# Feed-forward input products as seven block products of sums, in a two-layer decoder step on one Trainium2 core

## The diff under test

Pairs 0 and 1 of a layer stay as they are. For the other 20, the 1024 input columns are cut into two halves (4 chunks each), the output into gate and up columns, the rows into two halves of 288. That is a product of 2 x 2 blocks, and it is made by Winograd's form of Strassen's rule: seven block products in the place of eight, four sums of weight blocks, four sums of stream blocks, seven additions of the products. A block product is 4 chunks x 3 part products = 12 matmuls of 288 columns. So a pair takes 84 such matmuls instead of 96.

- GpSimd makes the four sums of weights of each pair, in place in the ring, 128 x 512 each.
- ScalarE and VectorE split gate weights (1024 columns), part of the up weights (512), and the sums (2 x 1024), each into a buffer of its own with its own semaphores.
- VectorE makes the sums of the stream once a layer (GpSimd one of them), and the seven additions of each pair, 288 columns each; ScalarE copies the first product out of PSUM.
- The norm's factor multiplies the gate alone on VectorE; the up side's factor is applied once to the sum of the second half's outputs.
- `h` goes to HBM in 8 pieces at the start of each feed-forward part, and comes back at its end, since its SBUF holds the sums of the stream meanwhile.

Core of the diff:

```diff
+            def weight_sums(q):                                   # GpSimd
+                w = block_ring(q)
+                a11, a21, a12, a22 = w[:, 0:KQ, 0:P], w[:, 0:KQ, P:2 * P], w[:, KQ:KD, 0:P], w[:, KQ:KD, P:2 * P]
+                pool.wait_ge(up_w_lo, q + 1)
+                nc.gpsimd.tensor_tensor(a22, a21, a22, ALU.add).then_inc(sum_made, 1)
+                nc.gpsimd.tensor_tensor(a21, a11, a21, ALU.subtract).then_inc(sum_made, 1)
+                pool.wait_ge(gate_w_lo, q + 1)
+                pool.wait_ge(sum_made, 4 * q + 2)
+                nc.gpsimd.tensor_tensor(a11, a22, a11, ALU.subtract).then_inc(sum_made, 1)
+                pool.wait_ge(sum_made, 4 * q + 3)
+                nc.gpsimd.tensor_tensor(a12, a12, a11, ALU.subtract).then_inc(sum_made, 1)
...
+            def block_products(l, half, q, norm):                 # TensorE
...
+                    for k in range(KQ):
+                        for i, j in ((0, 0), (1, 0), (0, 1)):
+                            last = mm(banks[:, bank, 0:HALF], lhs(i, k), rhs(j, k), start=(k == i == j == 0), stop=(k == KQ - 1 and j == 1))
+                    last.then_inc(product[m], 1)
...
+                pe.wait_ge(gate_w_lo, q + 1)
+                of_product(0, weights(1, 0), stream(0, 0))
+                pe.wait_ge(sums_lo, 2 * q + 1)
...
+                of_product(1, weights(3, 0), sums_of_stream(t2_parts))
+                of_product(2, weights(1, 0, KQ), stream(KQ, 0))
+                pe.wait_ge(sums_lo, 2 * q + 2)
...
+                of_product(3, weights(4, P), sums_of_stream(t1_parts))
...
+                of_product(4, weights(3, P), stream(0, HALF))
+                of_product(5, weights(4, 0), stream(KQ, HALF))
+                pe.wait_ge(up_w_lo, q + 1)
+                of_product(6, weights(2, 0), sums_of_stream(t4_parts))
...
+            def block_outputs(l, half):                           # ScalarE
+                qs = blocks_of(l, half)
+                for q in qs:
+                    u = q - BLOCKS * l + PLAIN
+                    act.wait_ge(product[0], q + 1)
+                    act.wait_ge(c11_made, q)
+                    f(p1_copy, product_sum(q, 0), ACT.Copy).then_inc(p1_copied, 1)
+                    if q > qs[0]:
+                        f_hi(l, half, q - 1)
+                    if q < qs[-1]:
+                        high_gate_w(l, half, q + 1)
+                        high_sums(l, half, q + 1, 0)
+                        high_sums(l, half, q + 1, 1)
+                    act.wait_ge(gate_normed, q + 1)
+                    f(gate[:, u % 2, :], gate[:, u % 2, :], ACT.Silu).then_inc(gate_ready, 1)
+                    if q + 1 < qs[-1]:
+                        high_up_w(l, half, q + 2)
+                f_hi(l, half, qs[-1])
...
+            def block_outputs(l, half):                           # VectorE
...
+                    v.tensor_tensor(u2, p6, p1_copy, ALU.add).then_inc(u2_made, 1)
+                    if q > qs[0]:
+                        f_of_block(l, half, q - 1)
...
+                    v.tensor_tensor(g[:, 0:HALF], p2, p1_copy, ALU.add).then_inc(c11_made, 1)
+                    if q > qs[0]:
+                        f_low(l, half, q - 1)
...
+                    v.tensor_tensor(u4, p5, u2, ALU.add).then_inc(u4_made, 1)
+                    if q < qs[-1]:
+                        low_gate_w(q + 1)
...
+                    v.tensor_tensor(up[:, HALF:T], p7, u4, ALU.add).then_inc(c22_made, 1)
+                    v.tensor_tensor(u2, p7, u2, ALU.add).then_inc(u3_made, 1)
...
+                    v.tensor_tensor(g[:, HALF:T], p3, u4, ALU.add).then_inc(c12_made, 1)
+                    dve.wait_ge(c12_made, q + 1)
+                    v.tensor_tensor(g, g, rstd, ALU.mult).then_inc(gate_normed, 1)
+                    if q < qs[-1]:
+                        low_sums(q + 1, 0)
...
+                    v.tensor_tensor(up[:, 0:HALF], p4, u2, ALU.add).then_inc(c21_made, 1)
+                    if q < qs[-1]:
+                        low_sums(q + 1, 1)
+                    if q + 1 < qs[-1]:
+                        low_up_w(q + 2)
+                f_of_block(l, half, qs[-1])
+                f_low(l, half, qs[-1])
...
             def feed_forward(l, norm):                            # VectorE
                 split_normed(norm, G_POST + l, G_PRE_F + l)
+                sums_of_stream(l)
                 dve.wait_ge(rstd_ready, norm + 2)
...
                 for half in range(2):
-                    for u in range(half * HF, (half + 1) * HF):
...
-                        low_weights()
...
+                    for part in range(2):
+                        low_sums(blocks_of(l, half)[0], part)
+                    block_outputs(l, half)
+                    low_weights()
+                    low_weights()
```

More of the change, by code:

```diff
@@ L31 @@
 LEVELS = 6
+PLAIN = 2
+KQ = KD // 2
 SAMPLE_LEVELS = 3
@@ L147, in add_ffn @@
             for u in range(half * HF, (half + 1) * HF):
-                add(w1[:, :, :, u * P:(u + 1) * P], KD, 2 * P, 2, split=True)
+                plain = u < PLAIN
+                if not plain:
+                    block_at.append(len(units))
+                add(w1[:, :, :, u * P:(u + 1) * P], KD, 2 * P, 2 if plain else 0, split=plain)
                 ffn_in_end.append(tiles)
+            TILES_IN.append(tiles)
             for c in range(0, D, P):
@@ L161, in trunk, with ffn_split, blocks_of @@
     add_ffn(1)
-    FFN_UNITS = 2 * (HF + KD)
+    FFN_UNITS = PLAIN + 2 * KD
+    BLOCKS = KF - PLAIN
+    def ffn_split(l):
+        return 4 + l * (FFN_UNITS + 14)
+    def blocks_of(l, half):
+        q0 = BLOCKS * l + (HF - PLAIN) * half
+        return range(q0, BLOCKS * (l + 1) if half else q0 + HF - PLAIN)
+    OUT_FIRST = {ffn_split(l) + PLAIN + KD * half: (l, half) for l in range(2) for half in range(2)}
+    OUT_SECOND = {s + 1: x for s, x in OUT_FIRST.items()}
     CHAIN_B = 4 + FFN_UNITS + 10
@@ L260, in trunk, with weights_of, block_ring, product_bank @@
         gate = qmem
+        QX = KQ * HALF
+        carry0 = CONSTS["carry"][0]
+        t1_parts, t2_parts = [[at_r(A_H + (2 * i + j) * QX, KQ, HALF) for j in range(2)] for i in range(2)]
+        t4_parts = [mkvt_r[:, 0:QX].rearrange("p (a b) -> p a b", a=KQ),
+                    consts_r[:, carry0:carry0 + QX].rearrange("p (a b) -> p a b", a=KQ)]
+        assert carry0 + QX <= CONSTS["ids"][0]
+        p1_copy = mkvt[:, QX:QX + HALF]
+        u2, u4 = [state[:, :, :, :].rearrange("p a c v -> p (a c v)")[:, i * HALF:(i + 1) * HALF] for i in range(2)]
+        up = arena[:, A_RSTD:A_RSTD + T]
+        def weights_of(g, q, j):
+            if g == 1:
+                return w_parts[0][j][:, 0:1024].rearrange("p (k n) -> p k n", k=KD)
+            if g == 2:
+                last = blocks_of(q // BLOCKS, int(q % BLOCKS >= HF - PLAIN))[-1]
+                o = 1024 + 512 * ((last - q + 1) % 2)
+                return w_parts[0][j][:, o:o + 512].rearrange("p (k n) -> p k n", k=KQ)
+            return w_parts[1][j][:, (g - 3) * 1024:(g - 2) * 1024].rearrange("p (k n) -> p k n", k=KQ)
+        def block_ring(q):
+            return ring[:, block_at[q] % RING, :].rearrange("p (k n) -> p k n", k=KD)
+        def product_bank(q, m):
+            l, half = q // BLOCKS, int(q % BLOCKS >= HF - PLAIN)
+            back = 7 * (blocks_of(l, half)[-1] - q) + 6 - m
+            return (2 * (TILES_IN[2 * l + half] % 3) + 7 - back) % 8
+        def product_sum(q, m):
+            return banks[:, product_bank(q, m), 0:HALF]
         sq_sum = state[:, :, :, :].rearrange("p a c v -> p (a c v)")[:, 0:T]
@@ L1361, in feed_forward @@
             def feed_forward(l, norm, new_x):
                 w1 = first_three(norm + 1, new_x)
+                project_parts(w1, P, x_parts, KD)
                 for half in range(2):
[L1364 to L1370, removed]
@@ L1371, in feed_forward @@
-                    for c in range(KD):
-                        project_parts(take_parts(), 0, f_parts, HF, new_f=None if c else KF * l + half * HF)
+                    qs = blocks_of(l, half)
+                    for q in qs:
+                        block_products(l, half, q, norm)
+                    for c in range(KD):
+                        w = take_parts()
+                        if c == 0:
+                            pe.wait_ge(c21_made, qs[-1])
+                            pe.wait_ge(p1_copied, qs[-1] + 1)
+                        elif c < 3:
+                            pe.wait_ge((u3_made, c21_made)[c - 1], qs[-1] + 1)
+                        project_parts(w, 0, f_parts, HF, new_f=None if c else KF * l + half * HF)
@@ L1786, in high_weights @@
                 act.wait_ge(weights_in[n % RING], landed(n))
-                if s >= 2:
+                if s in OUT_FIRST:
+                    act.wait_ge(product[6], blocks_of(*OUT_FIRST[s])[-1])
+                    act.wait_ge(product[2], blocks_of(*OUT_FIRST[s])[-1] + 1)
+                elif s in OUT_SECOND:
```

(112 more changed lines are left out.)

161 lines of the change are left out of this document (134 added, 27 removed).

## The program it belongs to

```python
h = h + rms_norm(mixed, W['g_post_mix'][l])
f = rms_norm(h, W['g_pre_ffn'][l]) @ W['w_ffn_in'][l]           # (rows, 1024) @ (1024, 5632)
f = (jax.nn.silu(f[..., :D_FF]) * f[..., D_FF:]) @ W['w_ffn_out'][l]
h = h + rms_norm(f, W['g_post_ffn'][l])
```

## Baseline

| what | value |
|---|---|
| median of 3 runs | 1914.75 us (1906.55 to 1922.79) |
| profiled execution, its own time | 1896.52 us |
| its span in the profile | 1894.7 us |
| TensorE matmuls busy | 1734.1 us (92%), 17006 of them |
| VectorE busy | 799.9 us (42%) |
| ScalarE busy | 588.0 us (31%) |
| GpSimd busy | 64.5 us (3%) |
| granted TensorE clock, mean | 0.968 of full speed |
| share of the chain that ended last at the matmuls of line 771 | 52% |

### Its profile

How to read it: one execution, slowest core, us unless ns; L and a number is a source line. 1 busy time by engine, 2 the same in 40 slices (tenths; PEclk the granted TensorE clock), 3 DMA queues, 4 the chain that set the end, 5 groups by cost and what they waited for, 6 DMA issues and landing times.

```text
span 1894.7 us, 37142 instructions
## 1 busy us (share of the span) xinstructions
PE 1734.1 (92%) x17006; PEld 1587.5 (84%) x17006; DVE 799.9 (42%) x1141; ACT 588.0 (31%) x985; POOL 64.5 (3%) x81
## 2 busy tenths in 40 slices
PE   7999998789688999999997999878878999999995
PEld 6677777679577999999997999665467999999994
DVE  3456224655435444134434465442135442244433
ACT  4225024333444321222113322445345121221122
POOL 0000015110000000000000000100000000000000
PEclk9999999999888999999999999989988999999998
DMA  8221130020333343555421521444642322332211
GB/s 297 74 75 45 61 103 4 3 59 4 122 94 117 109 143 130 197 167 161 135 81 52 196 67 35 136 134 130 172 133 58 95 67 64 106 88 83 62 47 50
DMA packets 208877, 187.38 MB, mean 99 GB/s; under 512 B 14040, under 2 KB 199512, under 8 KB 207568
## 3 DMA queue, kind: packets, MB, share of 16 engines
q1 hardware_dynamic: 205472, 170.74, 29.3%
q0 software_dynamic: 3248, 14.26, 2.2%
HBM read 170.72 MB, written 41.13 MB: 112 GB/s over the span
## 4 chain that ended last, share of the span: by engine, by line
PE 64%; ACT 4%; DVE 3%; issue 1%; POOL 0%; DVEq 0%; ACTq 0%; POOLq 0%
PE banks L771 52%; PE banks L1355 3%; PE banks L1115 2%; ACT arena L1651 2%; PE banks L736 1%; PE banks L1313 1%; PE banks L1222 1%; PE banks L1282 1%; PE banks L1240 1%; PE banks L1384 1%; DVE arena_r L2229 0%; DVE arena L2253 0%; ACT arena_r L1791 0%; DVE arena L2273 0%; ACT arena L1720 0%
## 5 line engine op out<-in xcount | busy, mean ns | idle before, releaser
L771 PE MATMUL banks<-arena_r 128*128 128x288 f32 x7440 | 993.0, 295 | 12.9 <-DVE arena_r L2242 12.9
L771 PEld LDWEIGHTS banks<-arena_r 128*128 128x128 f32 x7440 | 987.9, 189 | 15.0 <-issue 13.1
L2229 DVE TENSOR_TENSOR arena_r<-ring,arena_r 128x2048 fp32r<-128x2048 f32 (+2 forms) x84 | 166.8, 1987 | 212.8 <-ACT arena_r L1791 212.8
L1791 ACT ACTIVATE arena_r<-ring 128x2048 fp32r<-128x2048 f32 (+2 forms) x84 | 139.9, 1668 | 196.0 <-PE banks L771 195.9
L722 PE MATMUL banks<-arena,ring 128*128 128x288 f32 (+2 forms) x808 | 199.3, 408 | 0.9 <-ACT mkt L1511 0.7
L722 PEld LDWEIGHTS banks<-arena,ring 128*128 128x128 f32 (+2 forms) x808 | 150.5, 187 | 48.6 <-issue 1.0
L1115 PE MATMUL banks<-consts,arena 128*128 128x128 f32 (+3 forms) x548 | 82.8, 294 | 43.4 <-DVE arena L2276 12.8
L1115 PEld LDWEIGHTS banks<-consts,arena 128*128 128x128 f32 (+3 forms) x548 | 62.7, 152 | 65.5 <-DVE arena L2276 13.3
L1458 ACT ACTIVATE arena<-banks 128x576 f32<-128x576 f32 (+1 forms) x65 | 42.0, 648 | 223.8 <-PE banks L771 108.2
L2309 DVE TENSOR_TENSOR qmem<-banks,qmem 128x576 f32<-128x576 f32 x44 | 33.3, 757 | 164.8 <-PE banks L771 164.7
L1651 ACT ACTIVATE arena<-banks 128x512 f32<-128x512 f32 (+3 forms) x142 | 69.7, 525 | 95.5 <-PE banks L1115 62.6
(11 more groups left out here) (240 smaller groups left out, 1570.2 us busy)
## 6 DMA issues: line engine op xcount, KB each, us to landing
ring<-in_w_ffn_in SPq DMA_DIRECT2D x88, 512.0 KB, 5.1
ring<-in_w_ffn_out SPq DMA_DIRECT2D x32, 704.0 KB, 4.5
out<-in_cache_win_g SPq DMA_DIRECT2D x16, 1016.0 KB, 7.3
ring<-in_a_w_in SPq DMA_DIRECT2D x10, 1024.0 KB, 5.0
arena<-in_cache_win_g SPq DMA_DIRECT2D x80, 128.0 KB, 4.9
arena<-in_cache_mem SPq DMA_DIRECT2D x16, 512.0 KB, 4.8
arena<-in_cache_win_g SPq DMA_DIRECT2D x16, 512.0 KB, 5.2
out<-in_cache_win_g SPq DMA_DIRECT2D x8, 1008.0 KB, 7.6
```

What stands on the lines that cost most here:

```text
L771: last = mm(banks[:, s + a, 0:HALF], w[i][:, k, c0:c0 + P], x[j][:, k, a * HALF:(a + 1) * HALF], start=(k == 0 and m == 0), stop=(k == nk ...
L1791: last = f(hi[:, 0:nk * w], ring[:, n % RING, 0:nk * w], ACT.Copy)
L2229: last = v.tensor_tensor(lo, ring[:, n % RING, 0:nk * w], hi.bitcast(F32), ALU.subtract)
```

## Forecast, written ahead of the run

TensorE was taken to bound the feed-forward part. 64 us of matmuls saved, 48 us given back in the blocks and 40 us at the edges sum to +24 us, about 1938 us; range 1893 to 1982 us.

## On the chip

The edit cost 1.6% of the run time.

| | kernel before | changed kernel |
|---|---|---|
| median of the runs made together | 1910.65 us (1902.25 to 1922.79, 4 runs) | 1943.7 us (1937.39 to 1946.99, 4 runs) |
| ratio, with its 95% interval | | 1.0164 (1.0099 to 1.0229) |
| span of the profiled execution | 1894.7 us | 1945.1 us |
| feed-forward part of layer 0, first matmul to norm of its output | 424.8 us | 444.9 us |
| feed-forward part of layer 1 | 433.8 us | 447.0 us |

A forecast was written before the change was run, and what follows sets the result against it.

The forecast's parts named there:

- the blocks: Middle of the feed-forward parts: 40 blocks at 1.2 us over TensorE's work, 48 us given back.
- the edges: Each layer's start and each half's end: TensorE idle while splits or last outputs run, together 40 us given back.
- Matmuls saved: Feed-forward pairs: 12 matmuls fewer in each of 40 pairs, 64 us in all.
- TensorE's own work: In each block: 11.2 us of matmuls left, into which everything the change adds must fit.
- Block period: Each of 40 blocks: estimated 12.4 us, against 11.2 us of TensorE work.
- ring of dependences: In each block: gate split, sums, sum split, silu, first product's copy, gate times up, next gate split; some 10.5 us without waits.
- Half ends: Each half's end: last outputs and the output weights' splits in series, about 5 us, four times.
- Layer starts: Each layer's start: splits follow the norm, plain pairs last only some 6.4 us longer; 10 us of idle TensorE, twice.
- The rival in the prediction: GpSimd's sums fit between VectorE's operations: blocks 11.2 us, edges near 40 us, 1892 us; faster by over 1% had 0.23.

## Review

### Why the prediction was right in its sum, and wrong in its terms

The forecast was 1938 us, slower by over 1% with a chance of 0.50; the time was 1943.7 us, 1.6% slower. The two terms of what is given back were each off by over 20 us, in opposite directions: the blocks gave back 23 us and not 48, the edges 64 us and not 40. That the sum came within 6 us of the measured time is luck in that respect.

**The main cause, as measured.** The change takes 64 us of matmul time away (480 matmuls of 133.4 ns) and gives about 97 us back in the feed-forward parts: 23 us in the blocks (36 of the 40 follow another in their half, 0.64 us each), 64 us at the edges, and 10 us by which the matmuls of layer 0 had been quicker in the kernel before. The largest piece is the edges: at each layer's start and each half's end VectorE's and ScalarE's splits stand in series with TensorE. Moving these splits earlier in the instruction order, with no work added or removed, took the kernel from 1943.7 to 1895.3 us, 0.6% faster than the kernel before, and the two feed-forward parts from 892.0 to 849.9 us. The half ends alone are 30 us of these 42. The second piece is GpSimd's sums: with the sums on 8 of each 128 columns the changed kernel took 1903.4 us (its feed-forward parts 858.3 us), and with the moves as well 1863.9 us (816.0 us). Either piece alone is about as large as the loss, so neither is the whole of it.

**Matmuls saved: right.** 12 matmuls in each of 40 pairs, 64 us. With GpSimd's long sums taken out, the block period was 11.14 us, where the prediction had said 11.2 us for TensorE's own work.

**Block period: mis-sized.** "I estimate 12.4 us a block: 40 x 1.2 = 48 us given back." It was 11.84 us, so by the same count 40 x 0.64 = 26 us. The mechanism was right. A GpSimd operation and a VectorE operation with two SBUF operands exclude each other: of two that met, the one that waited took 1.90 us and the other its own 1.29 or 0.76 us. The Trainium skill, page "SBUF — State Buffer", section "SBUF: two separate sides", says that the two engines share a pair of ports as an exclusive lock that the loser waits for in full; the traces agree, with 758 ns stretched to 1333 ns by GpSimd additions whose results nobody used. The size was wrong because I added 1.9 us of such meetings in full to a ring of dependences of 10.5 us. VectorE's operations did take some 1.9 us a block longer than with the sums on 8 of 128 columns (1040.8 against 966.0 us of busy time, 40 blocks), but the period was only 0.70 us longer (11.84 against 11.14 us), 0.4 us of it to be seen as idle time of TensorE; the rest of the stretch fell into time in which VectorE had waited for products there.

**Half ends: right in idle time, short of the clock.** The forecast was about 5 us, four times; TensorE waited 5.05 or 5.06 us each time. The prediction left out what follows: behind the wait the granted clock stood at 0.50 to 0.62 in the mean of the next 4 us, at the level of 1.2 GHz for most of them, and the 528 matmuls behind it took 72.0 to 73.4 us instead of 70.6 us. With the splits moved, each half end gained 30.0 / 4 = 7.5 us in the feed-forward parts, half as much again as the wait that I had counted.

**Layer starts: a little short.** I said 10 us of idle TensorE, twice; it was 3.0 + 9.0 us, twice, part of it by GpSimd's sums (with the sums on 8 of 128 columns the 9.0 us became 4.5 us), and again half clock behind it: 60 matmuls in 10.5 us that take 8.24 us later. The Trainium skill, page "TensorE: Matmul & The Clock Gate", section "What's actually happening", says that an idle engine's clock falls to half and that activity brings it back; the granted clock of 0.50 behind the 9.0 us wait agrees.

**A wait that was not foreseen**: each second half begins with 1.84 us in which TensorE waits for the first sums' split. Together the edges' waits are 2 x 12.0 + 4 x 5.05 + 2 x 1.84 = 47.9 us, and the lower clock behind them adds some 16 us by the lengths of the matmul runs (2.3 + 2.0 us at the first blocks, 2.8 us at the first products, 7.4 us at the output products, 1.5 us at one second half). That is 64 us where 40 us had been forecast.

**The rival in the prediction** (the sums fit between VectorE's operations, 11.2 us a block, 40 us at the edges, 1892 us) was wrong on both numbers: the blocks took 11.84 us and the edges cost 64 us. Its 1892 us also lay just below the stated range, although faster by over 1%, below about 1896 us, had been given a chance of 0.23. But with the splits moved, at the half ends and at the layer starts, the kernel came out at 1895.3 us: a faster kernel was one reordering away.

**What the runs leave open.** With the splits moved and the sums on 8 of 128 columns the feed-forward parts took 816.0 us, where 858.7 - 64.0 = 794.7 us would be all of the saving. About 10 us of the gap are the kernel before's own, by the pace of its matmuls in layer 0 (last section), and 9.4 us are four waits of TensorE that are left (3.3 us at each layer's start, 1.4 us at each second half). How much of the 0.70 us a block is the exclusion and how much the splits' waiting for the sums also stays open. The way of `h` to HBM and back was not taken out by itself; the terms above (23, 64 and 10 us, of 97) leave hardly any time for it in the feed-forward parts.

### What to carry to other kernels

When a change lowers the work of the engine that bounds a stage, look first at the edges of the stretch, not at its middle: each place where a buffer is handed from one kind of work to the next can put the helpers' work in series, and such a wait can cost more than its length, because the clock can be lower behind it (here 7.5 us for a wait of 5.05 us; the waits of 0.4 us in the blocks left the clock at 1.00). Ask of each such place whether the helper's instruction could stand earlier in its own queue, where its buffer is already free. Of two engines that exclude each other, count not the sum of their busy times but how much of the stretched time lands in waits that were there anyway: here additions of the same total length, on which nobody waited, cost 0.24 us a block, and the real sums 0.70 us.

### What had not been expected

- The same matmuls ran at two paces under the same granted clock of 1.00: in the kernel before, 3024 of them took 393.4 us in layer 0 (130.1 ns each) and 403.5 us in layer 1 (133.4 ns). In the changed kernel the output products of both layers are near 133 ns where the clock is full (70.55 us for 528 with the half ends moved). That makes layer 0 of the kernel before some 10 us quicker than layer 1, and would explain why layer 0 lost 20.1 us and layer 1 only 13.2 us by the change. No run looked for its cause, and it was seen in one execution, one of the fastest of that kernel; whether others of it do the same is not shown.
- GpSimd's additions of 128 x 512 took 1.29 to 1.30 us undisturbed on 128 of each 256 columns of the ring, and two on 512 consecutive columns of the constants took 2.15 us, so 1.08 us each (1.04 us in the median of 160). These read the same operand twice, so the runs do not tell whether the columns or the operand make the difference.
